# A row-wise down product for the experts of layer 0, with gates split, loads moved ahead and two features moved in front of the transposes

## What was changed

- **ffn, layer 0**: for the 128 latent slots the hidden values become stationary and the down weights stream, 512 columns at a time, as in layer 1. For the 32 context slots, four column groups of the array take 32 columns each, one for each quarter of the output row, and 256 weight columns stream through each. The back transposes and ScalarE's copies are gone. The context result is 128 rows of 256 values, scattered into quarter rows. Both halves of the next down weights are loaded after the whole down product.
- **route, layer 0**: the context slots' values and indices are repeated for the four quarters.
- **hgrn**: absolute value, exponential and logarithm of the gates are made for the first groups of tiles (512 tokens in layer 0, 768 in layer 1), the rest after these groups' gates. In layer 1 the steps on the small vectors go ahead of them.
- **Loads**: small vectors of mlstm and hgrn, weights and vectors of mla and the gain rows of ffn are sent before their stage, by SyncE. In mla buffers change places for it, and the weights are scaled after the first tile.
- **front, layer 1**: two features of the input product are computed after the first group's transposes and two after the second's; before it was none and two.

```diff
@@ -46,7 +46,7 @@
         "mhalf": np.full((P, 80), -0.5),
-        "heads": s // DH == t // DH, "pick": s % 32 == np.arange(2)[None],
+        "quarter": np.broadcast_to(s // CAPC, (P, NE)), "heads": s // DH == t // DH, "pick": s % 32 == np.arange(2)[None],
         "mask0": np.where(s <= t, 0.0, NEG), "mask1": np.where(s >= t, 0.0, NEG),
...
@@ -524,13 +524,13 @@
                     turn(0, range(KD))
-                if l == 0:
-                    feature(0)
+                for m in range(1 + l):
+                    feature(m)
                 turn(1, range(KD))
-                for m in range(1 - l, 3 - l):
+                for m in range(1 + l, 3 + l):
                     feature(m)
                 turn(2, range(KD))
-                for m in range(3 - l, len(fm)):
+                for m in range(3 + l, len(fm)):
                     feature(m)
...
@@ -610,11 +610,13 @@
-            def sp(e):
+            def before(e):
                 for w in range(3):
...
                 e.dma_start(gainr[:, :], a["ml_norm_g"][l].partition_broadcast(P)).then_inc(S("gain_in"), 16)
+            def sp(e):
                 e.wait_ge(S("ml_step"), 11 * l + 10)
...
@@ -970,6 +972,9 @@
             outs = sorted(range(jo, NJ), key=lambda j: max(ORDER[0].index(j), ORDER[1].index(j)))
+            cut = P * sum(groups[g][1] for g in first)
+            assert sorted(groups[g][0] for g in first) == list(range(0, 2 * len(first), 2))
+            parts = [(2 * x, t0, t1) for t0, t1 in ((0, cut), (cut, T)) for x in range(2)]
...
@@ -1004,10 +1009,11 @@
-            def sp(e):
+            def before(e):
                 for n in range(2):
                     for d in range(2):
                         e.dma_start(LG[:, n, 2 * d:2 * d + 2], a["hg_lb_logits"][n, d].rearrange("(a p) -> p a", p=P)).then_inc(S("lb_in"), 16)
+                e.wait_ge(S("ml_gates"), 2 * l + 2)
                 e.dma_start(gainr[:, :], a["hg_norm_g"][l].partition_broadcast(P)).then_inc(S("gain_in"), 16)
...
@@ -1053,17 +1059,22 @@
+            def logs(e, n):
+                if l and n == 0:
+                    e.wait_ge(S("lb_step"), 1)
+                    act.did(e.activation(lx, lx, ACT.Exp, scale=-1.0))
+                for i, (x, t0, t1) in list(enumerate(parts))[2 * n:2 * n + 2]:
+                    e.wait_ge(S("hg_ax"), 4 * l + i + 1)
+                    act.did(e.activation(L[:, x:x + 2, t0:t1], L[:, x:x + 2, t0:t1], ACT.Exp, scale=-1.0))
+                act.settle(e)
+                if l and n == 0:
+                    e.activation(lx, lx, ACT.Ln, bias=1.0).then_inc(S("lb_step"), 1)
+                for x, t0, t1 in parts[2 * n:2 * n + 2]:
+                    e.activation(L[:, x:x + 2, t0:t1], L[:, x:x + 2, t0:t1], ACT.Ln, bias=1.0).then_inc(S("hg_ln"), 1)
             def sc(e):
-                if l:
-                    e.wait_ge(S("lb_step"), 1)
-                    act.step(e, e.activation(lx, lx, ACT.Exp, scale=-1.0))
-                    e.activation(lx, lx, ACT.Ln, bias=1.0).then_inc(S("lb_step"), 1)
-                for x in range(4):
-                    e.wait_ge(S("hg_ax"), 4 * l + x + 1)
-                    act.did(e.activation(L[:, x], L[:, x], ACT.Exp, scale=-1.0))
-                act.settle(e)
-                for x in range(4):
-                    e.activation(L[:, x], L[:, x], ACT.Ln, bias=1.0).then_inc(S("hg_ln"), 1)
+                logs(e, 0)
                 if l:
...
@@ -1100,6 +1111,7 @@
                     prep(g)
+                logs(e, 1)
                 for n, (g, k) in enumerate(items):
...
@@ -1122,12 +1134,14 @@
             def ve(e):
-                for x in range(4):
-                    e.scalar_tensor_tensor(L[:, x], ZF[:, x, :], -1.0, ZF[:, x, :], ALU.mult, ALU.max).then_inc(S("hg_ax"), 1)
                 if l:
...
                     e.scalar_tensor_tensor(lx, lm, -1.0, lm, ALU.mult, ALU.max).then_inc(S("lb_step"), 1)
+                for x, t0, t1 in parts:
+                    z = ZF[:, x:x + 2, t0:t1]
+                    e.scalar_tensor_tensor(L[:, x:x + 2, t0:t1], z, -1.0, z, ALU.mult, ALU.max).then_inc(S("hg_ax"), 1)
+                if l:
                     e.wait_ge(S("lb_step"), 2)
...
@@ -1135,7 +1149,7 @@
                     z, lf = ZF[:, :, span(g)], F[:, :, span(g)]
-                    e.wait_ge(S("hg_ln"), 4 * (l + 1))
+                    e.wait_ge(S("hg_ln"), 4 * l + (2 if g in first else 4))
                     e.scalar_tensor_tensor(lf, z, 0.0, L[:, :, span(g)], ALU.min, ALU.subtract).then_inc(S("hg_lf"), 1)
...
@@ -1325,16 +1339,16 @@
             QT = [V(1024 * n, (MH, P)) for n in range(2)]
-            wq = V(2048, (2, MH * DQK))
-            wkv = V(3584, (MH * (DN + DV),))
+            wq = V(35040, (2, MH * DQK))
+            wkv = V(36576, (MH * (DN + DV),))
             XQ = [V(4608 + 768 * n, (MH, DQK)) for n in range(2)]
-            PT = [V(n, (NJ, P)) for n in (6144, 7424, 8704, 35040)]
+            PT = [V(n, (NJ, P)) for n in (6144, 7424, 8704, 2048)]
             KT = V(37600, (MH, T))
...
             PB = [V(29920 + n * 1280, (T,)) for n in range(2)]
-            SQK, SQQ = V(47840, (MH, DQK)), V(36832, (MH, DQK))
-            RTK, RTQ = V(36320, (MH, DR)), V(36576, (MH, DR))
+            SQK, SQQ = V(47840, (MH, DQK)), V(3840, (MH, DQK))
+            RTK, RTQ = V(3328, (MH, DR)), V(3584, (MH, DR))
             turns = {w: TM[:, JC:, 768 + 64 * n:832 + 64 * n] for n, w in enumerate("qk")}
...
@@ -1362,7 +1376,10 @@
-            def sp(e):
+            def before(e):
+                e.wait_ge(S("hg_fk"), sum(len(g) for g in HG_GROUPS[:l + 1]))
+                e.wait_ge(S("hg_gg"), l + 1)
                 e.dma_start(wq, a["mla_w_uq"][l].rearrange("(k p) n -> p k n", p=P)).then_inc(S("la_in"), 16)
...
@@ -1509,10 +1526,11 @@
                             e.tensor_scalar(v, v, cr[:, c_, j:j + 1], float(w) ** 0.5, ALU.mult, ALU.mult).then_inc(S("la_c"), 1)
-                e.wait_ge(S("la_in"), 128 * (l + 1))
-                e.tensor_scalar(wkv, wkv, gkv, None, ALU.mult).then_inc(S("la_w"), 1)
-                for k in range(2):
-                    e.tensor_scalar(wq[:, k, :], wq[:, k, :], gq[:, k:k + 1], None, ALU.mult).then_inc(S("la_w"), 1)
+                    if j == 0:
+                        e.wait_ge(S("la_in"), 128 * (l + 1))
+                        e.tensor_scalar(wkv, wkv, gkv, None, ALU.mult).then_inc(S("la_w"), 1)
+                        for k in range(2):
+                            e.tensor_scalar(wq[:, k, :], wq[:, k, :], gq[:, k:k + 1], None, ALU.mult).then_inc(S("la_w"), 1)
                 for n, w in enumerate("qk"):
...
@@ -1905,15 +1923,15 @@
             if over and l == 0:
-                e.wait_ge(S("ff_dn"), i * 8 + (4 * (h + 1) - 8 + HEAD))
+                e.wait_ge(S("ff_dn"), i * 3 + HEAD)
             elif over:
-                e.wait_ge(S("ff_dn"), i * 2 + (8 * NE + h - 1 + HEAD))
+                e.wait_ge(S("ff_dn"), i * 2 + (3 * NE + h - 1 + HEAD))
             v = a["ex_w_down"][l].rearrange("e (k p) n -> e p k n", p=P)
...
         GL, GC = small[:, 0:16], small[:, 16:32]
-        IG, IS, CG = (small[:, 32 + 16 * n:48 + 16 * n].bitcast(U32) for n in range(3))
+        IG, IS, CG, CQ = (small[:, 32 + 16 * n:48 + 16 * n].bitcast(U32) for n in range(4))
...
@@ -1993,13 +2011,17 @@
                 if l == 0:
-                    dve.did(e.tensor_copy(IF[32:48, 0:CAPC], IX[32:48, 0:CAPC]))
+                    dve.step(e, e.tensor_copy(IF[32:48, 0:CAPC], IX[32:48, 0:CAPC]))
+                    for v in (VL, IF):
+                        dve.did(e.tensor_copy(v[32:48, CAPC:].rearrange("p (g t) -> p g t", t=CAPC),
+                                              v[32:48, 0:CAPC].unsqueeze(1).broadcast_to([NE, 3, CAPC])))
                     dve.settle(e)
...
                 if l == 0:
-                    dve.did(e.tensor_copy(GC[0:CAPC, :], ps[0:CAPC, 6, 64:80]))
+                    dve.did(e.tensor_copy(GC, ps[:, 6, 64:80]))
+                    dve.did(e.scalar_tensor_tensor(CQ, ps[:, 6, 80:96], 4.0, K("quarter"), ALU.mult, ALU.add))
                     dve.did(e.tensor_copy(CG[0:CAPC, :], ps[0:CAPC, 6, 80:96]))
...
@@ -2031,12 +2053,16 @@
             dst = xres if l == 0 else out[0]
+            quarters = xres.rearrange("t (g c) -> (t g) c", g=4)
             E0 = NE * l
             per = 4 if l == 0 else 2
+            def before(e):
+                e.dma_start(G2, modd[2 * l + 1, 5 * D:6 * D].partition_broadcast(P)).then_inc(S("ff_g2"), 16)
+                for g in range(0 if l else 4):
+                    e.dma_start(G2C[32 * g:32 * g + 32], modd[0, 5 * D + 256 * g:5 * D + 256 * g + 256].partition_broadcast(32)).then_inc(S("ff_g2"), 16)
             def sp(e):
-                for s in range(2):
-                    e.dma_start(G2[:, s, :], modd[2 * l + s, 5 * D:6 * D].partition_broadcast(P)).then_inc(S("ff_g2"), 16)
                 with e.Fori(1, NE) as i:
...
@@ -2063,14 +2089,14 @@
```

(73 more changed lines are left out.)

## What the kernel has to compute

```python
def _expert_choice_ffn(h, router_w, w_gate, w_up, w_down):
    b, n, _ = h.shape
    cap = EC_CAPACITY * n // N_EXPERTS
    aff = jax.nn.softmax((h @ router_w).astype(jnp.float32), axis=-1)
    gate, idx = lax.top_k(jnp.swapaxes(aff, 1, 2), cap)
    bidx = jnp.arange(b)[:, None, None]
    xs = h[bidx, idx]
    hid = jax.nn.silu(jnp.einsum('becd,edf->becf', xs, w_gate)) * jnp.einsum('becd,edf->becf', xs, w_up)
    out = jnp.einsum('becf,efd->becd', hid, w_down) * gate[..., None].astype(h.dtype)
    return jnp.zeros_like(h).at[bidx, idx].add(out)

# the gates of the second recurrence (hgrn), one direction d
        pre, low = f[:, :, d], lb[d]
        log_f = jnp.logaddexp(jnp.log(low), jnp.log1p(-low) + jax.nn.log_sigmoid(pre))
        k = (1.0 - low) * jax.nn.sigmoid(-pre)
```

## Baseline

| what | value |
|---|---|
| measured time, median of three | 4617.71 us (4616.89 to 4626.27) |
| the profiled execution: time, span | 4620.09 us, 4618.3 us |
| busy in the span: PE, DVE, ACT, POOL | 4051.2, 1456.4, 1065.2, 637.8 us |
| ffn of layer 0, gate and up products (L2108) | 561.2 us over 16 experts |
| ffn of layer 0, down product (L2123) | 282.4 us over 16 experts |
| stretch 1621 to 2520 us, most of ffn of layer 0 | PE busy 888.4 of 899 us, clock 1.00, 233 GB/s |
| highest DMA rate of a slice in ffn of layer 1 | 319 GB/s |

### One profiled run, no edit

One profiled execution on the slowest core, in us unless ns is written; L12 is line 12 of the kernel. 1 busy time (PEld: TensorE's weight loads), 2 busy tenths in 40 slices (PEclk: granted clock), 3 DMA queues, 4 the chain that ended last, 5 costly groups with the idle time before them and its releaser, 6 DMA issues. The chain is left out here.

```text
span 4618.3 us, 54289 instructions
## 1 busy us (share of the span) xinstructions
PE 4051.2 (88%) x21820; PEld 2915.9 (63%) x21820; DVE 1456.4 (32%) x2993; ACT 1065.2 (23%) x2269; POOL 637.8 (14%) x798
## 2 busy tenths in 40 slices
PE   8999679689989599999997899657798895999998
PEld 3467568456655399999997468657465543444444
DVE  1011576555542411111111101666455514111111
ACT  2100431356641011111110200430565510000000
POOL 0000375300000001101100000564200000000000
PEclk9999756789989799999999999656899996999999
DMA  6433110000023367777774210200000043899896
GB/s 206 141 119 132 40 35 1 13 1 1 1 78 109 122 222 251 244 245 241 245 242 154 70 23 24 57 2 13 1 1 1 1 160 123 308 313 319 313 313 205
DMA packets 316334, 587.71 MB, mean 127 GB/s; under 512 B 28915, under 2 KB 68659, under 8 KB 315139
## 3 DMA queue, kind: packets, MB, share of 16 engines
q1 hardware_dynamic: 305412, 547.62, 33.9%
q0 software_dynamic: 10752, 37.75, 3.8%
HBM read 547.43 MB, written 37.91 MB: 127 GB/s over the span
## 5 line engine op out<-in xcount | busy, mean ns | idle before, releaser
L2108 PE MATMUL ps<-arena 128*128 128x160 f32 x4096 | 561.2, 300 | 3.7 <-DVE arena L2201 3.7
L2108 PEld LDWEIGHTS ps<-arena 128*128 128x128 f32 x4096 | 558.9, 191 | 4.0 <-issue 3.8
L2144 PE MATMUL ps<-arena 128*128 128x512 f32 x1024 | 444.8, 595 | 2.9 <-DVE arena L2201 2.9
L545 PE MATMUL ps<-arena 128*128 128x256 f32 (+3 forms) x1856 | 384.0, 368 | 0.0
L1652 PE MATMUL ps<-arena 96*128 96x512 f32 (+1 forms) x800 | 337.1, 558 | 51.0 <-ACT arena L1402 48.5
L545 PEld LDWEIGHTS ps<-arena 128*128 128x128 f32 x1856 | 332.9, 191 | 62.6 <-issue 20.9
L2144 PEld LDWEIGHTS ps<-arena 128*128 128x128 f32 x1024 | 195.7, 191 | 249.1 <-issue 249.1
L1402 ACT ACTIVATE arena<-ps,small 128x512 f32<-128x512 f32 (+1 forms) x400 | 275.6, 696 | 317.4 <-DVE small L1571 302.0
L489 PE MATMUL ps<-arena 128*128 128x512 f32 (+1 forms) x896 | 337.0, 536 | 3.1 <-DMA arena<-in_w_in 3.1
L1255 PE MATMUL ps<-arena 64*128 64x64 f32 (+1 forms) x2160 | 222.2, 397 | 92.7 <-POOL arena L1018 64.4
L1652 PEld LDWEIGHTS ps<-arena 96*128 96x128 f32 x800 | 151.0, 201 | 212.4 <-ACT arena L1402 111.2
(11 more groups left out here) (332 smaller groups left out, 4451.3 us busy)
## 6 DMA issues: line engine op xcount, KB each, us to landing
arena<-in_ex_w_gate SPq DMA_DIRECT2D x64, 2048.0 KB, 7.8
arena<-in_ex_w_up SPq DMA_DIRECT2D x64, 2048.0 KB, 12.8
arena<-in_ex_w_down SPq DMA_DIRECT2D x64, 2048.0 KB, 9.7
arena<-in_ada_w SPq DMA_DIRECT2D x42, 1024.0 KB, 7.2
arena<-in_w_in SPq DMA_DIRECT2D x20, 512.0 KB, 4.8
arena<-nmd SPq DMA_DIRECT2D x18, 512.0 KB, 4.5
xnd<-arena SPq DMA_DIRECT2D x18, 512.0 KB, 2.9
arena<-in_w_out SPq DMA_DIRECT2D x4, 2048.0 KB, 10.4
```

What stands on the lines that cost most here:

```text
L545: mm = e.matmul(ps[:, 4 + m % nb, c0:c1], hT[:, k, j * P:(j + 1) * P], tview(n)[:, k, c0:c1], start=k == 0, stop=k == KD - 1)
L2108: mm = e.matmul(ps[:, 3 + f % 3, 256 * n:256 * n + tw], w[:, k, f * P:(f + 1) * P], XT[:, k, 0:tw], start=k == 0, stop=k == KD - 1)
L2144: mm = e.matmul(ps[:, 2 + 2 * h + n, :], XT[:, k, 0:P], w[:, k, 512 * h:512 * h + 512], start=k == 0, stop=k == KD - 1)
```

## Expected

The prediction took TensorE as never idle in layer 0's experts and didn't expect weights to bound it afterwards. Terms of 29 + 2.5 + 16 + 8 + 5 + 4 = 64 us, 60 kept, gave 4558 us, between 4532 and 4590.

## Timing with the edit

The kernel now needs 1.6% less time.

The changed kernel takes 4547.74 us (median of four, 4545.15 to 4556.24), against 4620.34 us (4616.89 to 4626.27) for the kernel before in the same series. The ratio is 0.9842, with a 95% interval of 0.983 to 0.9853: 68 to 79 us less. The profiled execution spans 4543.3 us.

The account below looks back on a forecast made before the run.

Parts of the forecast that it names:

- never idle: Experts of layer 0: TensorE never idle; gate and up take 35.1 us an expert, down product with transposes 19.92 us.
- the new stretch: Layer 0 experts, down product: 19.9 us becomes 18.1 an expert, 29 us over sixteen; transposes and ScalarE's copies go.
- the latent part: Layer 0 experts, row-wise down product for 128 latent slots: 32 records of 434 ns, 13.9 us.
- the context part: Layer 0 experts, 32 context slots: 64 records of 256 columns in four column groups, 65 ns each, 4.2 us.
- 29 + 2.5 us: Experts' stage of layer 0: 29 us from sixteen experts, an estimated 2.5 from the stage's shorter tail.
- The way to slower: Layer 0 context product: without column-group overlap, 64 records at 217 ns, 7.9 us more an expert, near 4710 us; slower 0.04.
- Attention's weights sent ahead: Before attention: small vectors and weights sent ahead save 5 us.
- The second recurrence: Layer 0: exponentials and logarithms need two fifths, 6 us; layer 1: 6 us for late small vectors, 4 for shorter passes.
- Convolution's vectors sent ahead: Before the convolution: small vectors and weights sent ahead save 8 us.
- Two features sooner in layer 1's front: Front of layer 1: features put sooner fill perhaps 4 us.
- The sum: Whole kernel: 29 + 2.5 + 16 + 8 + 5 + 4 = 64 us, of which 60 kept.
- 4 held back: Whole kernel: of the 64 us sum only 60 kept, as some waits move behind others.

## Afterwards

### Why the prediction was right

**The outcome and its main cause.** I had forecast 4558 us, faster, and the kernel takes 4547.74 where it took 4620.34. The largest part, 38.9 us, is the experts' stage of layer 0 (924.4 to 885.5 us), and its cause is that nothing is turned back any more. I had called TensorE never idle there. It is close to that, 888.4 of 899 us at a granted clock of 1.00 before the change, but it waited 0.47 us in each expert for ScalarE's last copy, between the column product and the back transposes:

```profile
2122.53 1.09 PE L2129 MATMUL ps<-cst,arena 128*128 128x128 f32 x8 [0.47 <-ACT arena L2191]
...
2123.45 1.04 PE L2131 MATMUL ps<-cst,arena 128*32 128x128 f32 x8
```

From the down product's start to the next expert's gate product it took 19.92 us, of which 17.65 were the column product; the row-wise form takes 17.66 us of product, and 17.52 from start to start, as neighbouring groups overlap a little. When the old column product and ScalarE's copies were kept and only the back transposes with their wait were left out, the stretch became 17.49 us, the stage 885.5 us and the kernel 4583.85 us. With the row-wise product alone added to the old kernel the stage became 885.4 us and the kernel 4582.19 us.

**What the product costs.** That the two forms cost the same can be counted: 128 records of 160 columns stream 20480 columns, and 32 of 512 (16384) with 64 of 256 in four column groups at once (4096) stream 20480 too. I had priced the new stretch at 18.1 us, 13.9 for the latent part and 4.2 for the context part at 65 ns a record. The first was right (14.00). The second was the term that I sized wrongly: 57 ns a record, 3.66 us. The 0.54 us more make 8.6 us in sixteen experts. I had put the stage at 29 + 2.5 us; it gave 38.9, of which the tail has 2.0: from TensorE's last product to the first scatter it was 3.33 us and is 1.32.

**The way to slower.** I had said that without overlap of the four column groups the time would be near 4710 us. With the loops exchanged, so that neighbouring records use the same group, a record took 180 ns, the stage 1011.2 us and the kernel 4662.84 us: slower than before, as forecast, but 47 us short of that time, in one execution. I had priced a record at 217 ns; the 37 ns less are 38 us in 1024 records. So the order, column group innermost, carries 126 us. The Trainium skill, page "TensorEngine Tiling (Array Packing)", section "Key Properties", says that different tiles of the array can load weights and multiply in parallel; by that rule groups that alternate go faster than one group in turn, and the 57 against 180 ns of these traces agree.

**Attention's weights sent ahead.** Forecast 5 us, measured about 14.7: over one profiled execution each of four kernels with the old attention code and three with the new, the stage's mean went from 520.7 to 513.6 us in layer 0 and from 478.5 to 470.9 in layer 1. I had counted only the wait for the load, 2.40 us before the first scaling of the weights in layer 0. I had left out that VectorE scaled all the latent tiles before the weights, 4.83 us in one row of the kernel before:

```profile
845.95 4.83 DVE L1511 TENSOR_SCALAR arena<-arena,latent 128x256 f32<-128x256 f32 x20
...
853.18 0.75 DVE L1513 TENSOR_SCALAR arena<-arena,small 128x1024 f32<-128x1024 f32 x1 [2.40 <-DMA small<-in_mla_k_qk_g]
...
855.05 3.78 PE L1634 MATMUL ps<-arena 128*128 128x512 f32 x4 [7.37 <-DVE arena L1515]
```

So the first product started 9.1 us into the stage (855.05 - 845.95) and starts at 2.5 now. With the scaling alone put back behind the tiles it starts at 6.6, and the two stages lose 6.0 us. The other 8.7 go with the load and the buffers that changed places for it. The load moved the first product of layer 0 by 2.5 us, so not all of them are explained, and what of them is whose was not tried.

**The second recurrence.** Forecast 16 us: 6 in layer 0, 10 in layer 1. The first product comes 6.3 us sooner after the stage's start in layer 0 (20.66 to 14.37 us) and 10.4 sooner in layer 1 (29.78 to 19.35). The rows are the kernel before and then the changed one, layer 0 and then layer 1:

```profile
649.40 2.08 PE L1255 MATMUL ps<-arena 64*128 64x128 f32 x16 [26.03 <-POOL arena L1018]
...
3052.52 2.08 PE L1255 MATMUL ps<-arena 64*128 64x128 f32 x16 [35.13 <-POOL arena L1018]
```

```profile
639.97 2.08 PE L1269 MATMUL ps<-arena 64*128 64x128 f32 x16 [20.64 <-POOL arena L1024]
...
2982.80 2.08 PE L1269 MATMUL ps<-arena 64*128 64x128 f32 x16 [24.71 <-POOL arena L1024]
```

The stage's means over four kernels with the old code and three with the new fall from 218.8 to 211.1 and from 201.5 to 193.9 us, 15.3 together. With the split alone undone the stages took 216.4 and 197.3 us, 8.7 more, and the first product came at 20.88 and 23.14 us. So in layer 0 the whole earlier start is the split's. In layer 1 the split has 3.8 us of it, and the other 6.6 go with the small vectors, now loaded ahead and worked on first; of these the stage kept about 4.2 (201.5 to 197.3). In layer 0 no small vectors stand ahead of the gates, and the 2.4 us between 218.8 and 216.4 go with the clock: the old code took 217.3 and 217.6 us at a mean granted clock of 0.59, 219.2 at 0.57 and 221.1 at 0.56, the new code 212.3 and 211.1 at 0.59 and 209.8 at 0.61, and the kernel without the split 216.4 at 0.60. With the clock at 0.59 on both sides the change is worth 5.8 us there, close to the 6 of the forecast.

In layer 1, ScalarE had switched tables four times before the first gates' exponential, 1.28 us each, and now does so twice. The Trainium skill, page "ScalarE: Activation LUTs", section "Table sets: the hidden batching unit", says that tables are loaded as named sets and not by function, and names one set that holds both exponential and logarithm. These traces don't bear that out for the two: they show a load at each turn from exponential to logarithm and back, so here the two did not share the set in use.

**Convolution's vectors sent ahead.** Forecast 8 us, and this step was wrong: ScalarE had waited 4.45 and 4.00 us for them, but the first product of the stage (PE) waits for VectorE. In layer 0 of the kernel before, and then of the changed one:

```profile
499.63 2.24 DVE L733 SCALAR_TENSOR_TENSOR arena<-arena 128x80 f32<-128x80 f32 x1 [3.02 <-POOL arena L642]
500.64 1.45 ACT L694 ACTIVATE arena<-arena,small 128x1280 f32<-128x1280 f32 x1 [4.45 <-DMA small<-in_ml_conv_b]
...
505.83 1.04 PE L856 MATMUL ps<-arena,cst 128*128 128x40 f32 x4 [10.07 <-DVE arena L751]
```

```profile
499.76 2.24 DVE L735 SCALAR_TENSOR_TENSOR arena<-arena 128x80 f32<-128x80 f32 x1 [3.02 <-POOL arena L644]
...
505.62 1.05 PE L858 MATMUL ps<-arena,cst 128*128 128x40 f32 x4 [9.73 <-DVE arena L753]
```

VectorE's first step waits for GpSimd's copies, 3.02 us in both kernels, and from there VectorE works almost without a pause up to the step that the product needs. That product comes 9.1 us into the stage in the kernel before and 8.8 in the changed one; the second product comes 1.4 us sooner (13.8 to 12.4). Over four kernels with either code the stages fall from a mean of 131.4 to 129.8 us and from 117.0 to 116.0, about 2.7 us together. In the changed kernel's own profile layer 0 shows 3.3 us, but two other executions of the same code show 1.2 and 1.3 (130.8 and 130.7 against 132.0). From the windows of 590 to 625 us, for the changed kernel and then for the kernel that scales attention's weights behind the tiles, whose code up to there is the same (busy us of PE, PEld, DVE, ACT, POOL, then the granted clock, DMA share, GB/s):

```profile
590.00:625.00 35.00, 29.33 (x153) 27.43 (x152) 28.12 (x72) 11.26 (x36) 24.89 (x35) 0.60 0.18 50
```

```profile
590.00:625.00 35.00, 33.19 (x160) 31.07 (x159) 27.50 (x73) 11.49 (x37) 25.27 (x34) 0.50 0.21 60
```

The clock was granted at 2.4 GHz for part of that stretch in one execution (0.60) and at 1.2 GHz throughout in the other (0.50). The new code took 128.7 and 128.8 us in the two executions with 0.60 there and 130.8 and 130.7 in the two with 0.50; the old code took 132.0, 131.8 and 131.0 with 0.50, and 130.7 with 0.55. So about 2 us of the profile's difference go with the clock, and at 0.50 on both sides the change is worth 0.9 us in layer 0.

**Two features sooner in layer 1's front.** Forecast 4 us; the stage's mean fell from 374.0 to 370.6 us over four kernels with either code, 3.4 us, and the wait that was to be filled did shrink: after the first and the second group TensorE had stood idle for 3.29 and 2.56 us, and now for 0.73 and 0.99. The step was right, though no kernel had this part alone, and one of the four old values (376.8, the others 372.9 to 373.4) lifts the mean by about 1 us.

**The sum.** I had forecast 60 us, a sum of 64 less 4 held back, and 72.6 came. Two terms were too small (the experts by 7.4 us, attention by 9.7) and one too large (convolution by 5.3). The 4 us were held back the wrong way, and I had put nothing on wout and route, which became 4.6 us shorter in the profiled executions. Of that 3.2 us are layer 1's (205.4 to 202.2), and they were there with the row-wise product and its routing alone too (202.2); why is not shown. The main mechanism was as forecast, but part of the closeness is luck: with convolution priced rightly and the other errors as they are, the forecast would have been 16 us off and not 10.

### What to carry to other kernels

Count streamed columns before calling one form of a product faster: here both stream 20480 and take 17.65 and 17.66 us, and what the new form saves is the turning back around it. Price an operation that leaves a saturated queue by taking its whole stretch, from what stands before it to what comes after, not by its pace: fourteen transposes at 0.133 us were 1.9 us by pace and 1.1 when left out. And a wait that ends earlier pays only on the engine whose work comes last: two loads' waits of 4.45 and 4.00 us on ScalarE, beside a VectorE that was needed longer, brought about 2.7 us, while attention's load with a wait of 2.40 us, moved together with the work ordered in front of it, brought 14.7 us in two layers. Last, read a difference of a few us from executions at the same granted clock.

### What the runs showed of the hardware

A record with 32 stationary columns and 256 streamed ones took 57 ns (58.6 us over 1024) when its neighbours were in other column groups and 180 ns (184.0 over 1024) when they were in the same one. One with 128 stationary and 256 streamed columns took 220 ns (196.9 us over 896 in the front of both kernels) at full clock. I had expected the 180 to be the 217 of my estimate; why it is shorter the runs leave open.

Stages with a mean granted clock of 0.99 repeat closely: the experts of layer 0 with the row-wise product took 885.4 to 885.7 us in four executions, and those of layer 1 711.5 to 712.1 in eight. Stages in which the clock moves between its two levels spread more for the same code: 209.8 to 212.3, 217.3 to 221.1 and 476.1 to 482.2 us. In layer 0's second recurrence the longer ones are those with the lower clock (217.3 us at 0.59, 221.1 at 0.56). In such stages a term of a few us can be read only from several executions.
